# Norms and first stage reordered, and three gate-MLP weight chunks loaded in another stage

### Which function is being tuned?

```python
def rms_norm(x):
    y = x * lax.rsqrt(jnp.mean(x * x, axis=-1, keepdims=True) + EPS)
...
def modulate(h, shift, scale):
    return rms_norm(h) * (1 + scale) + shift
...
for i in range(DEPTH):                 # 2
    sh1, sc1, g1, sh2, sc2, g2 = adaln(c, w_mod[i], b_mod[i])
    if i % 2 == 0:                     # context tokens get csh1, csc1 from c_ctx
        out = mixer_diff_na(modulate(h, sh1, sc1), modulate(hc, csh1, csc1), ...)
    else:
        out = chunk_spatial_gating(modulate(h, sh1, sc1), ...)
    h = h + g1 * out
    h = h + g2 * peer(modulate(h, sh2, sc2), w_query[i], sub_keys[i], u_emb[i], v_emb[i])
return rms_norm(h) * final_norm_g
```

### What does the change do?

The first modulation weights are loaded ahead of x. In the first stage both norms' squares and sums come first, TensorE does the second modulation row ahead of norm 0, and VectorE scales the context and sums four modulation weight parts later, between and behind the splits of x. The later modulation parts are spread over steps 4 and on of the projection instead of steps 1 and on. In norms 2 to 5 all eight squares are paired, so that TensorE sums four tiles instead of five; VectorE makes all the pairs of norms 2 and 4, and the last two of norms 3 and 5. The diagonal product is gone: TensorE spreads the inverse roots with four matmuls whose stationary operand is the root column, broadcast, and whose moving operand is the identity. The first query products and the first gate product begin with the two terms that need only the rounded x. Chunks 0 to 2 of the gate MLP's weights are loaded at tiles 106, 108 and 110 of layer 0's up stage instead of tiles 64 to 66 of its down stage.

```diff
@@ -67,6 +67,7 @@
 NHI = NKEY // TOPK
 GSCALE = float(2 ** 15)
 LEAD = 112
+GATE_AT = (106, 108, 110)
 NPK = PH * TOPK
 SUM_AT = 8
 NVROW = 4
...
@@ -498,9 +499,9 @@
         mlanded = [16 * (m // PARTS - NFIRST + 1) for m in range(PARTS * NCH)]
         SOON = NP1 + PARTS
-        PART_AT = {m: -1 if m < SOON else 1 + (m - SOON) * (NIN * KT - 4) // (PARTS * NCH - SOON)
+        PART_AT = {m: -1 if m < SOON else 4 + (m - SOON) * (NIN * KT - 7) // (PARTS * NCH - SOON)
                    for m in range(NP1, PARTS * NCH)}
-        MOD_AT = {i: min(max(PART_AT[PARTS * i + PARTS - 1] + 3, 2), NIN * KT - 1) for i in range(NFIRST, NCH)}
+        MOD_AT = {i: min(max(PART_AT[PARTS * i + PARTS - 1] + 3, 5), NIN * KT - 1) for i in range(NFIRST, NCH)}
         units = []
@@ -533,8 +534,14 @@
         sh1, sc1, g1, sh2, sc2, g2 = [KT * n for n in range(6)]
         NORMS = [(hT, T, xm, 0, sh1, sc1, 0), (ctxT, TC, xc, 0, sh1, sc1, 1), (hT, T, xm, 0, sh2, sc2, 0),
                  (hT, T, xm, 1, sh1, sc1, 0), (hT, T, xm, 1, sh2, sc2, 0), (hT, T, xm, None, None, None, 0)]
-        PAIRS = (0, 2, 4)
-        SUMMED = (0, 2, 4, 6, 7)
+        SUMMED = (0, 2, 4, 6)
+        POOL_PAIRS = {2: 0, 3: 2, 4: 0, 5: 2}
+
+        def paired(n, j):
+
+            if j < POOL_PAIRS[n]:
+                return sq_paired, sum(POOL_PAIRS[w] for w in range(2, n)) + j + 1
+            return sq_joined, sum(len(SUMMED) - POOL_PAIRS[w] for w in range(2, n)) + j - POOL_PAIRS[n] + 1
         def squares(n, k):
@@ -639,13 +646,13 @@
                              a[kind][layer].rearrange("(k p) n -> p k n", p=P)[:, :, c * CW:(c + 1) * CW]
                              ).then_inc(w_in[slot_of[n]], 16)
-            sp.dma_start(hT[:, :, :], a["xT"].rearrange("(k p) t -> p k t", p=P)).then_inc(h_in, 16)
             def load_first(c):
                 sp.dma_start(modall[:, c, :, :],
                              a["w_mod"][0].rearrange("(k p) n -> p k n", p=P)[:, :, c * CW:(c + 1) * CW]
                              ).then_inc(modall_in[c], 16)
             load_first(FIRST_ORDER[0])
+            sp.dma_start(hT[:, :, :], a["xT"].rearrange("(k p) t -> p k t", p=P)).then_inc(h_in, 16)
             load_first(FIRST_ORDER[1])
             sp.dma_start(ctxT[:, :, :], a["ctxT"].rearrange("(k p) t -> p k t", p=P)).then_inc(ctx_in, 16)
             load_first(FIRST_ORDER[2])
@@ -755,6 +762,12 @@
                     piece = (m - HOTS_AT) // 2 - NB // NCHT
                     if m % 2 == 0 and 0 <= piece < NCHT * NPIECE:
                         store_gates(layer, piece // NPIECE, piece % NPIECE)
+                    if layer == 0 and m in GATE_AT:
+                        if m == GATE_AT[0]:
+                            sp.wait_ge(pick_ready, TT)
+                            for n in range(2):
+                                sp.wait_ge(G_stored[n], 16 * NPIECE * NCHT // 2)
+                        load_chunk(W_GIN + GATE_AT.index(m))
                     if m == LEAD:
                         load_V(layer, 0)
                         load_V(layer, 1)
@@ -777,8 +790,6 @@
                     if m + 4 < NT:
                         load_act(layer, m + 4)
                         load_gates(layer, m + 4)
-                    if layer == 0 and 64 <= m < 64 + RING:
-                        load_chunk(W_GIN + m - 64)
                     if layer == 0 and m == 72:
                         for dst, name in ((lng, "ln_g"), (lnb, "ln_b"), (bsb, "b_s")):
                             sp.dma_start(dst[tuple(slice(None) for _ in dst.shape)],
@@ -813,6 +824,15 @@
                 if NORMS[n][4] is not None:
                     shift(n)
+            def first_squares(n):
+                for k in range(KT):
+                    nc.scalar.activation(squares(n, k), NORMS[n][0][:, k, :], ACT.Square).then_inc(sq_ready, 1)
+
+            def first_roots(n):
+                width = NORMS[n][1]
+                act_e.wait_ge(ms_ready, n + 1)
+                nc.scalar.activation(RINV[n][:, 0:width], RINV[n][:, 0:width], ACT.Sqrt).then_inc(rms_ready, 1)
+
             def stats(n, while_added=None, while_summed=None):
                 src, width, dst, layer, sh, sc, who = NORMS[n]
                 if n >= 2:
@@ -859,10 +879,14 @@
             nc.scalar.activation(warm[:, :], ones[:, 0:1], ACT.Sqrt)
             act_e.wait_ge(h_in, 16)
-            stats(0, None, lambda: row_to_sbuf(0))
+            first_squares(0)
+            row_to_sbuf(0)
             act_e.wait_ge(ctx_in, 16)
-            stats(1, None, lambda: row_to_sbuf(1))
+            first_squares(1)
+            row_to_sbuf(1)
+            first_roots(0)
             row_to_sbuf(2)
+            first_roots(1)
             def split_in(i):
                 n = W_IN + i // KT
@@ -1145,28 +1169,27 @@
             def square_sums(n, j):
                 k = SUMMED[j]
-                if k in PAIRS:
-                    pe.wait_ge(sq_paired, (n - 2) * len(PAIRS) + j + 1)
-                else:
-                    pe.wait_ge(sq_ready, n * KT + k + 1)
+                pe.wait_ge(*paired(n, j))
                 sums = ps[:, NORM_BANK[n], 0:TT]
                 if j == 0:
                     nc.tensor.matmul(sums, zero_row[:, :], zero_row[:, 0:TT], start=True, stop=False)
                 for r in range(TT):
                     mm = nc.tensor.matmul(sums[:, r:r + 1], squares(n, k)[:, r * P:(r + 1) * P], ones[:, 0:1],
-                                          start=False, stop=(k == KT - 1 and r == TT - 1))
+                                          start=False, stop=(j == len(SUMMED) - 1 and r == TT - 1))
                 mm.then_inc(sq_summed, 1)
             def spread_norm(n):
-                pe.wait_ge(rdiag_ready, n - 1)
-                nc.tensor.matmul(ps[:, R_BANK, :], ones[:, :], rdiag[:, :, :].rearrange("p r t -> p (r t)"),
-                                 start=True, stop=True).then_inc(rspread_mm, 1)
+                pe.wait_ge(root_ready, n - 1)
+                for r in range(TT):
+                    mm = nc.tensor.matmul(ps[:, R_BANK, r * P:(r + 1) * P], roots[:, 1, r:r + 1].to_broadcast([P, P]),
+                                          ident[:, :], start=True, stop=True)
+                mm.then_inc(rspread_mm, 1)
             pe.wait_ge(consts_in, 64)
             pe.wait_ge(cond_ready, 1)
             modulation_rows(0)
+            modulation_rows(1)
             norm(0)
-            modulation_rows(1)
             pe.wait_ge(ms_ready, 1)
             norm(1)
@@ -1293,10 +1316,22 @@
                     av(u - 1)
             pe.wait_ge(o_out, NU)
-            def mix_products(g, ready, count, tile, sem, bias=None, after=None):
+            def mix_products(g, ready, count, tile, sem, bias=None, after=None, rounded=None):
                 for k in range(KT):
                     pe.wait_ge(mix_split, g * KT + k + 1)
+                    if rounded is not None and k < KT - 1:
+                        pe.wait_ge(x_ready, rounded + k + 1)
+                        for j in range(4):
+                            for i in (0, 2):
+                                w, x = tile(g, k, j)[i]
+                                nc.tensor.matmul(ps[:, g % 2 * 4 + j, :], w, x, start=(k == 0 and i == 0), stop=False)
+                        pe.wait_ge(ready, count + k + 1)
+                        for j in range(4):
+                            w, x = tile(g, k, j)[1]
+                            mm = nc.tensor.matmul(ps[:, g % 2 * 4 + j, :], w, x, start=False, stop=False)
+                        mm.then_inc(mix_used, 1)
+                        continue
                     pe.wait_ge(ready, count + k + 1)
                     for j in range(4):
                         bank = ps[:, g % 2 * 4 + j, :]
@@ -1346,19 +1381,24 @@
                                               keysT[:, n, :], start=True, stop=True)
                     mm.then_inc(score_done, 1)
-                def query(n, k):
+                def query(n, k, terms=(0, 2, 1)):
                     slot, cols = query_tile(layer, n)
                     hi, lo = qhi_of(layer, n)[:, k, :], ring_lo[slot][:, k, cols]
-                    for j, (w, x) in enumerate(((hi, xhi), (hi, xlo), (lo, xhi))):
+                    pairs = ((hi, xhi), (hi, xlo), (lo, xhi))
+                    for j in terms:
+                        w, x = pairs[j]
                         mm = nc.tensor.matmul(query_bank(n), w, x[:, k, :],
-                                              start=(k == 0 and j == 0), stop=(k == KT - 1 and j == 2))
+                                              start=(k == 0 and j == 0), stop=(k == KT - 1 and j == 1))
                     return mm
                 pe.wait_ge(U_split, layer * (HP + REST_AT) + NQ1)
                 for k in range(KT):
+                    pe.wait_ge(x_ready, (2 * layer + 2) * KT + k + 1)
+                    for n in range(NQ1):
+                        query(n, k, (0, 2))
                     pe.wait_ge(x_split, 2 * layer * KT + k + 1)
```

(59 more changed lines are left out.)

### Where does the old version spend its time?

One profiled execution on the slowest core, in us unless ns is written; L12 is line 12 of the kernel. 1 busy time (PEld: TensorE's weight loads), 2 busy tenths in 40 slices (PEclk: granted clock), 3 DMA queues, 4 the chain that ended last, 5 costly groups with the idle time before them and its releaser, 6 DMA issues.

```text
span 3425.5 us, 45726 instructions
## 1 busy us (share of the span) xinstructions
PE 3332.6 (97%) x17156; PEld 2898.6 (85%) x17156; DVE 2171.2 (63%) x4135; ACT 1100.6 (32%) x1507; POOL 1844.5 (54%) x1170
## 2 busy tenths in 40 slices
PE   7999889999999999999999989999999999999998
PEld 3887568888888888999999768888888888999998
DVE  6777720788545324998997320688555224999997
ACT  3216633333334322222223333333334322222222
POOL 0000033367888743776762453467888743777761
PEclk9999989999999999999999999999999999999999
DMA  7776030357989956999995220355669956999995
GB/s 287 259 265 246 26 148 1 111 148 200 229 200 178 185 156 233 367 360 377 400 370 201 74 101 35 106 141 144 147 147 180 180 161 221 365 361 359 362 360 202
DMA packets 542768, 735.38 MB, mean 215 GB/s; under 512 B 243922, under 2 KB 376659, under 8 KB 525908
## 3 DMA queue, kind: packets, MB, share of 16 engines
q1 hardware_dynamic: 386900, 530.65, 47.6%
q0 software_dynamic: 118784, 134.68, 15.5%
q10 hardware_dynamic: 36864, 67.13, 5.4%
HBM read 612.48 MB, written 119.80 MB: 214 GB/s over the span
## 4 chain that ended last, share of the span: by engine, by line
PE 90%; DMA 4%; DVE 2%; ACT 1%; issue 1%; POOL 1%; SPq 0%; DVEq 0%; ACTq 0%
PE ps L1390 38%; PE ps L1435 29%; PE ps L1202 5%; PE ps L1353 5%; PE ps L1304 5%; DMA act_scratch<-act_st 3%; PE ps L1230 2%; PE ps L1262 1%; PE ps L1242 1%; DMA Gin<-GH_scratch 1%; PE ps L1410 1%; PE ps L1345 1%; PE ps L1156 1%; PE ps L1116 0%; DMA modall<-in_w_mod 0%
## 5 line engine op out<-in xcount | busy, mean ns | idle before, releaser
L1527 POOL DMA_INDIRECT G_scratch<-pick,gidx x512 | 888.5, 1735 | 279.3 <-issue 210.9
L1390 PE MATMUL ps<-xhi,Uhi 128*128 128x512 f32 x2048 | 800.5, 391 | 2.4 <-DVE Ulo L1848 2.4
L1390 PE MATMUL ps<-xhi,Ulo 128*128 128x512 f32 x2048 | 797.3, 389 | 0.0
L1390 PE MATMUL ps<-xlo,Uhi 128*128 128x512 f32 x2048 | 796.7, 389 | 0.0
L1435 PE MATMUL ps<-Hhi,Vhi 128*128 128x384 f32 x2048 | 687.3, 336 | 10.5 <-DVE Hlo L2058 10.5
L1435 PE MATMUL ps<-Hhi,Vlo 128*128 128x384 f32 x2048 | 685.5, 335 | 0.0
L1435 PE MATMUL ps<-Hlo,Vhi 128*128 128x384 f32 x2048 | 685.4, 335 | 0.0
L1848 DVE TENSOR_TENSOR Ulo<-Uraw,Uhi 128x1024 fp32r<-128x1024 f32 x230 | 281.6, 1226 | 576.9 <-ACT Uhi L991 575.3
L1054 ACT CAST Vhi<-Vraw 128x1024 fp32r<-128x1024 f32 x256 | 269.8, 1054 | 790.6 <-PE ps L1435 761.8
L1534 POOL DMA_INDIRECT picked<-act_scratch,aidx x256 | 384.0, 1500 | 232.2 <-DMA act_scratch<-act_st 154.8
L1013 ACT ACTIVATE act_st<-ps 128x512 f32<-128x512 f32 x256 | 153.2, 598 | 943.6 <-DMA act_scratch<-act_st 600.9
(11 more groups left out here) (287 smaller groups left out, 4051.1 us busy)
## 6 DMA issues: line engine op xcount, KB each, us to landing
Uraw<-in_UT SPq DMA_DIRECT2D x128, 1024.0 KB
Vraw<-in_V SPq DMA_DIRECT2D x256, 512.0 KB, 5.7
act_scratch<-act_st ACTq DMA_DIRECT2D x256, 256.0 KB, 2.0
act<-act_scratch SPq DMA_DIRECT2D x256, 192.0 KB
modw<-in_w_mod SPq DMA_DIRECT2D x80, 512.0 KB, 4.7
G_scratch<-zeros SPq DMA_DIRECT2D x32, 1024.0 KB, 10.7
Gin<-G_scratch SPq DMA_DIRECT2D x256, 128.0 KB
ring<-in_query SPq DMA_DIRECT2D x8, 2048.0 KB, 7.9
```

The source lines that it names most:

```text
L1390: mm = nc.tensor.matmul(up_bank(m), w, x[:, k, :], start=(k == 0 and j == 0), stop=(k == KT - 1 and j == 2))
L1527: nc.gpsimd.indirect_dma_start(G_dram[layer].rearrange("m p (t o) -> (m p t) o", o=1), bass.IndirectOffsetOnAxis(ap=gidx[r][:, h * TOPK + ...
```

### How long did it take before?

| | |
|---|---|
| time, median of 3 runs | 3425.69 us (3424.5 to 3427.16) |
| profiled execution | 3427.31 us, span 3425.5 us |
| TensorE (PE) busy | 3332.6 us, 97% |
| VectorE (DVE) busy | 2171.2 us, 63% |
| GpSimd (POOL) busy | 1844.5 us, 54% |
| ScalarE (ACT) busy | 1100.6 us, 32% |
| DMA | 735.38 MB, mean 215 GB/s |
| the chain that ended last | PE 90%, DMA 4%, DVE 2% |

### What was expected?

The prediction took TensorE to bound the kernel, so only its gaps pay: start 6, norms 15 and down stages 4 us sum to 25 us, taking 3425.7 to about 3401 us, range 3389 to 3414.

### Faster or slower?

Faster: a run takes 1.1% less time than it did.

The changed kernel takes 3387.17 us (median of 4 runs, 3385.4 to 3390.24), the kernel before 3426.14 us beside it: a ratio of 0.9888, 95% interval 0.9871 to 0.9905. It is 39 us faster, and faster than the whole predicted range. The profiled execution took 3385.4 us with a span of 3383.6 us, 41.9 us shorter than the span of before.

A forecast was written before the change was run, and what follows sets the result against it.

The forecast's parts named there:

- the norms: Five-step norms between stages: pair-sum waits, column sums, diagonal product and remainders saved, less the joins; net 15 us gain.
- the down stages: Down stages' waits for the activations' remainders, 10.5 us in all: 6 us won, 2 us given back, net 4 us.
- GpSimd's pairs: At the norms, TensorE's 7.9 us of waiting for GpSimd's pair sums should be removed by joins on VectorE.
- the fifth group of column sums: At four norms, one of five groups of column sums goes, a fifth of 6.43 us each: 5 us gain.
- the wait behind the weight chunks: In the down stages, 6 us of the 10.5 us waits taken as due to the weight chunks loaded there.
- 2 us in the up stage: Loss subtracted for the chunks' 6 MB late in the up stage, where activations' stores and U loads also run.
- VectorE's joins: At four norms, one join of about 0.7 us behind the last square: 3 us subtracted.
- The start: First stage up to the projection: begins about 9 us earlier, then waits about 3 us; net gain 6 us.
- the diagonal: At four norms, the diagonal product of 0.69 us goes: 3 us gain.
- the early start: At three norms, starting on the rounded half saves one remainder of about 0.75 us: 2 us gain.
- the fifth weight row: In the first projection, 9.4 us of VectorE work precede this row's split, so TensorE waits about 3 us there.

### Why was the prediction wrong?

**The main cause of the measured outcome.** TensorE's gaps were closed at the start, at the four later norms and in the first down stage, and behind some of them its clock no longer fell. Undone one part at a time, from the changed kernel's 3387.2 us: the norms' new steps (four sums, no diagonal, first products on the rounded half) cost 14.7 us, the pair sums back on GpSimd 10.5 us, the three chunks back in the down stage 8.6 us, the first stage's old order 7.5 us. That is 41.3 us against the 39.0 us measured. The prediction of 25 us named the places, and sized the norms (15 us) and the down stages (4 us) too small.

**The step that failed** is the pricing of a gap at its idle time, and of a short operation at its mean duration, as if TensorE's clock were the same around them. GpSimd's pairs were put at 7.9 us and cost 10.5 us; the fifth group of column sums at 5 us, and it cost 7.6; the wait behind the weight chunks at 6 us, and it cost 8.2 in its stage. The trace of before already showed otherwise: behind a wait of 3.47 us the granted clock fell to 0.50, and the next twelve matmuls ran 0.43 us apart instead of 0.23, which is 2.4 us more. In the changed kernel with the pair sums put back on GpSimd, filling that wait with 16 products that nothing uses kept the clock at 1.00 until the sums were done and made the two stages concerned 2.8 and 3.3 us shorter, though TensorE did more. In the whole kernel, however, only 1.1 us of that was measured, within the runs' spread. So the clock is shown as the cause within a stage, not over the whole kernel.

The amounts that the sum took off missed too: 2 us in the up stage, where about 1 us at most was measured, and 3 us for VectorE's joins, which no run undoes alone. The start was put 1.5 us too low.

The Trainium skill, "TensorE: Matmul & The Clock Gate", section "HAM oscillation — how this bites in real kernels", describes such a kernel: TensorE waits for a DMA between groups of matmuls, and each next group starts at half rate, so the price is paid at every wait. This trace agrees, with 0.43 against 0.23 us behind the wait of 3.47 us, which here was for GpSimd.

**The pair sums.** Predicted: 7.9 us less the joins. Measured: with the pairs put back on GpSimd alone, each of the two stages is 6.2 us longer for a wait of 3.5 us, and the kernel 10.5 us. The joins on VectorE, for which 3 us were subtracted, cannot be read apart from the group of sums that they save. At norm 2 TensorE waits 1.57 us for the last pairs, where it waited 0.31 us, and then sums 16 records instead of 24; from the last square to the end of the sums it takes 2.1 us after and 1.9 us before. At norm 3 it waits for no join.

**The norms' steps.** Predicted: 5 us for the fifth group of sums, 3 us for the diagonal and 2 us for the early start, 10 us less 3 us for the joins. Measured, with just these steps undone: 14.7 us in the kernel and 13.0 us in the stages, of which the sums are 7.6, the diagonal 2.9 and the early start 2.4 us. So the sums are the term that was mis-sized. At norm 3 the granted clock falls while the sums run, here before (window, TensorE's busy time and records, granted clock, DMA share, GB/s):

```profile
1869.00:1871.00 2.00, 2.00 (x19) 1.00 0.03 8
1871.00:1873.00 2.00, 2.00 (x13) 0.61 0.00 0
1873.00:1875.40 2.40, 2.34 (x11) 0.50 0.00 0
```

and TensorE's timeline after:

```profile
1844.05 4.14 PE L1177 MATMUL ps<-ones,sq 128*128 128x1 f32 x32
1848.90 2.08 PE L1184 MATMUL ps<-ident,roots 128*128 128x128 f32 x8 [0.70 <-DVE roots L1651]
...
1852.66 0.77 PE L1328 MATMUL ps<-mixhi,ghi 128*128 128x512 f32 x1 [1.69 <-ACT ghi L863]
```

The sums went from 6.43 to 4.14 us, 2.3 us instead of the 1.3 us of a fifth: the group that was cut away is one that ran behind the fall. (With just these steps undone they took 5.92 us.) The wait for the roots went from 1.50 to 0.70 us as predicted, the spread took 2.08 us as before, and the wait for the first product's operand went from 2.48 to 1.69 us.

**The down stage.** Predicted: 6 us, less 2 us given back in the up stage. Measured: 8.6 us with the three weight chunks put back alone, the first down stage 543.1 against 534.9 us. TensorE waits 4.8 us there in the middle of the stage, and behind a wait of 3.88 us some 15 matmuls run 0.32 us apart instead of 0.17, about 2.2 us more. What the chunks hold up, by the chain that ended last, are loads of the gates: in that stretch it runs through two of them, of 13.8 and 9.6 us (three in the kernel before, of 14.4, 9.6 and 12.4 us), and with the chunks moved the chain there is TensorE alone. The price in the up stage was hardly there: 714.3 us with the chunks, 713.4 without.

**The first stage** was right in its mechanism and nearly in its size: a start 9 us earlier, then a wait of 3 us for the fifth weight row, net 6 us. Measured: the projection starts at 48.7 us (58.5 before, 57.6 in the changed kernel with the old order), waits 2.2 us there, and the kernel is 7.5 us slower with the old order.

**Not explained by the change** is the second down stage, 538.2 before and 535.1 us after, where nothing differs. TensorE's wait at its start was 2.9 us before, 1.3 us after, and 1.5 to 2.6 us in the five kernels that undo a part of the change. In that one profile of before the granted clock also fell behind it, to 0.66 over the next 5 us; behind the 2.6 us, with the norms' steps undone, it stayed at 1.00. Whether that is chance was not tried.

### What carries over to other kernels?

Price a gap of TensorE by the granted clock behind it, not by the idle time alone: a wait of 3.5 us cost its stage 6.2 us here. A high busy share can hide this, since slow matmuls count as busy: of the 41.9 us by which the span fell, 14.1 us came out of TensorE's busy time, some 10 us of them (an estimate, from the records that stayed) from the same work running faster, while its share went from 97% to 98%. The Trainium skill, "Trainium Kernel Development and Optimization", section "Performance Expectations", calls matmul busy time a bad metric for how close a kernel is to the roofline, because matmuls are pipelined; this trace agrees that the share misleads, here by the clock. Where a large load stands decided its price here: 6 MB cost about 1 us at most in a stage with the DMA engines 71% busy, and 8 us in one at 97%.

### What did the runs show of the hardware?

Useless matmuls can pay for themselves within a stage: in the changed kernel with the pair sums back on GpSimd, 16 of them in a wait of 3.47 us shortened the stage by about 3 us. But how long the lower clock lasted behind the norm differed between the two profiles. The first 6 us of the queries behind norm 2, with the wait unfilled (window, TensorE's busy time and records, granted clock, DMA share, GB/s):

```profile
495.68:498.68 3.00, 3.00 (x7) 0.52 1.04 437
498.68:501.68 3.00, 3.00 (x15) 1.00 0.74 311
```

and filled:

```profile
492.13:495.13 3.00, 3.00 (x7) 0.50 1.02 431
495.13:498.13 3.00, 3.00 (x8) 0.51 1.01 429
```

The same matmuls, 22 of them in six microseconds or 15: part of what was won ahead of the norm was lost behind it. In the changed kernel itself it was 16 (seven and nine). What decides it was not tried.
